# Two attentions rebuilt: values as the stationary operand, heads in pairs, probabilities divided on GpSimd

**Profiler page.** The page is one execution under the profiler, slowest core; times in us unless marked ns, Lnnn a source line. Parts: engine busy times, 40 slices in busy tenths (PEclk is TensorE's granted clock), DMA queues, the critical chain, the costliest instruction groups (busy, mean ns, idle before and its releaser), DMA issues.

```text
span 2131.0 us, 21529 instructions
## 1 busy us (share of the span) xinstructions
PE 1817.9 (85%) x9073; PEld 1231.1 (58%) x9073; DVE 883.1 (41%) x1249; ACT 531.7 (25%) x875; POOL 136.7 (6%) x120
## 2 busy tenths in 40 slices
PE   4886999899999979499886888897689989998993
PEld 3664457688888846255665776685354444444440
DVE  6653552654355257144566555444341111111112
ACT  2221322443244143134354221122121111111110
POOL 0000000010010000300001221200000000000000
PEclk8986559999999999655898988997889999999997
DMA  9551002213412400800110000000529999999994
GB/s 358 207 206 65 0 1 80 80 34 95 158 60 68 159 0 0 188 1 1 59 61 0 1 1 1 1 1 6 236 80 366 393 392 396 379 396 394 395 382 178
DMA packets 120148, 313.19 MB, mean 147 GB/s; under 512 B 25712, under 2 KB 73712, under 8 KB 92272
## 3 DMA queue, kind: packets, MB, share of 16 engines
q1 hardware_dynamic: 101424, 235.59, 30.2%
q10 hardware_dynamic: 14016, 71.96, 8.3%
q0 software_dynamic: 4608, 4.21, 0.6%
HBM read 305.44 MB, written 18.87 MB: 152 GB/s over the span
## 4 chain that ended last, share of the span: by engine, by line
PE 75%; DVE 13%; ACT 5%; DMA 3%; issue 2%; SPq 1%; ACTq 1%; POOL 0%; DVEq 0%; POOLq 0%
PE bank L2146 11%; PE bank L146 9%; PE bank L148 9%; PE bank L147 9%; PE bank L2095 6%; PE bank L2164 5%; PE bank L1582 5%; PE bank L788 4%; PE bank L799 2%; PE bank L812 2%; PE bank L424 1%; PE bank L1672 1%; PE bank L1671 1%; DVE dn_c L1708 1%; DMA weight_ring<-mod_w_dram 1%
## 5 line engine op out<-in xcount | busy, mean ns | idle before, releaser
L2146 PE MATMUL bank<-weight_ring,residual_T 128*64 128x512 f32 x768 | 230.1, 603 | 1.0 <-DVE indices L2342 1.0
L2391 DVE COPY y<-bank 128x512 f32<-128x512 f32 x32 | 22.1, 692 | 331.3 <-PE bank L2164 331.3
L2146 PEld LDWEIGHTS bank<-weight_ring,residual_T 128*64 128x64 f32 x768 | 69.9, 138 | 135.3 <-issue 130.4
L146 PE MATMUL bank<-mlp_hT_hi,w_mlp_hi 128*128 128x512 f32 x352 | 138.4, 393 | 9.7 <-DVE mlp_hT_lo L455 9.7
L147 PE MATMUL bank<-mlp_hT_lo,w_mlp_hi 128*128 128x512 f32 x352 | 137.8, 391 | 0.0
L148 PE MATMUL bank<-mlp_hT_hi,w_mlp_lo 128*128 128x512 f32 x352 | 137.7, 391 | 0.0
L349 DVE TENSOR_TENSOR w_mlp_lo<-weight_ring,w_mlp_hi 128x1024 fp32r<-128x1024 f32 (+1 forms) x60 | 79.8, 1332 | 133.9 <-ACT w_mlp_hi L342 133.9
L146 PE MATMUL bank<-hT_hi,w_hi 128*128 128x512 f32 (+2 forms) x272 | 115.4, 424 | 21.1 <-DVE w_lo L349 9.0
L349 DVE TENSOR_TENSOR w_lo<-weight_ring,w_hi 128x1024 fp32r<-128x1024 f32 x60 | 72.7, 1223 | 115.2 <-ACT w_hi L342 115.2
L2164 PE MATMUL bank<-expert_down,hidden 128*64 128x512 f32 x512 | 115.4, 593 | 0.5 <-ACT hidden L2450 0.5
L2146 PE MATMUL bank<-expert_up,residual_T 128*64 128x512 f32 x256 | 115.0, 603 | 0.0
(11 more groups left out here) (413 smaller groups left out, 3442.7 us busy)
## 6 DMA issues: line engine op xcount, KB each, us to landing
expert_down<-w_down_dram ACTq DMA_DIRECT2D x64, 1024.0 KB, 13.4
weight_ring<-w_gate_dram SPq DMA_DIRECT2D x48, 1024.0 KB, 6.0
weight_ring<-w_up_dram SPq DMA_DIRECT2D x48, 1024.0 KB, 9.3
weight_ring<-mod_w_dram SPq DMA_DIRECT2D x12, 2048.0 KB, 10.9
weight_ring<-w_in_dram SPq DMA_DIRECT2D x11, 2048.0 KB, 10.6
weight_ring<-ffn_up_dram SPq DMA_DIRECT2D x20, 1024.0 KB, 7.7
expert_up<-w_gate_dram SPq DMA_DIRECT2D x16, 1024.0 KB, 12.7
expert_up<-w_up_dram SPq DMA_DIRECT2D x16, 1024.0 KB, 17.1
```

The source lines that it names most:

```text
L146: t.do.matmul(out, lhs[0], rhs[0], start=first, stop=False)
L2146: last = t.do.matmul(bank[half * CAP:(half + 1) * CAP, :], src[:, k, at:at + CAP], sides[half][:, k], start=k == 0, stop=k == DC - 1)
```

**Timings so far.**

| | before |
|---|---|
| median of 3 runs | 2131.73 us (2130.89 to 2136.71) |
| the profiled execution | 2132.83 us, span 2131.0 us |
| TensorE matmul busy | 1817.9 us (85%) |
| VectorE / ScalarE / GpSimd busy | 883.1 / 531.7 / 136.7 us |
| mean granted TensorE clock | 0.874 |
| DMA, mean over the span | 147 GB/s |

**Task.**

```python
# first block: causal "forgetting" attention; F = cumsum(log_sigmoid(forget logit))
s = einsum('bqhd,bkhd->bhqk', q * Dh**-0.5, k) + F[t] - F[s]
s = where(qpos >= kpos, s, -inf)
o = einsum('bhqk,bkhd->bqhd', softmax(s, -1), v)
x = x + g1 * (concat(o, pool) @ w_out)
...
# second block: neighbourhood attention (a bias table with a window mask in the kernel)
logits = einsum(q_row, k_win) * Dh**-0.5 + bias
o = einsum(softmax(logits), v_win)
attn = rms_norm(o, attn_out_g)          # over all 512 channels of a token
dn = bidirectional_gated_deltanet(...)
x = x + concat(attn, dn) @ w_out
```

**Patch.** The units are reordered: a pair of heads, then the query tile, then the head of the pair. The two scores of a pair of heads are issued one behind the other, on rows 0 to 63 and 64 to 127 of TensorE, into two of four banks. In the first attention the causal mask is no longer added by VectorE but as one more matmul (identity by mask) per unit. VectorE takes the reciprocal of each unit's sum, and GpSimd multiplies the unit's probabilities by it ahead of the transposes. The values (128 by 64) are now the stationary operand and the turned probabilities stream, so that the output comes out channel by token, and the turn of the rows with its copy falls away. There are six buffers for probabilities and four for turned ones instead of three and three. The second attention's norm over channels is now made in the DeltaNet stage: GpSimd squares the output, TensorE sums the squares with a matrix of ones, ScalarE takes a root, VectorE the reciprocal and the products. Lines removed are left out here where the code above shows them.

```diff
@@ -740,161 +740,143 @@
...
+UNITS = [(i, h) for pair in range(HEADS // 2) for i in range(TT) for h in (2 * pair, 2 * pair + 1)]
+PAIRS = len(UNITS) // 2
+PROBS, TURNED = 6, 4
 class Attention:
...
+    def __init__(self, m, first, name, qkv, probs_at, turned_at, causal):
         self.m, self.first, self.causal = m, first, causal
         self.qT, self.kT, self.vt = qkv
...
+        self.probs = [m.place(f"{name}_probs{i}", probs_at + i * T, T) for i in range(PROBS)]
+        self.turned = [m.place(f"{name}_turned{i}", at, T) for i, at in enumerate(turned_at)]
         self.neg_max, self.total, self.inverse = (m.tiny(TT, HEADS) for _ in range(3))
...
+    def width(self, n):
+        return (UNITS[n][0] + 1) * P if self.causal else T
+    def copied(self, n):
+        return self.m.sem["turned_a" if n % 2 else "turned_v"], (self.first + n) // 2 + 1
+    def chunk(self, pair):
+        sem = self.m.sem["row_lo" if self.causal else "attended"]
+        return sem, pair + 1, self.m.bank[6 + pair % 2]
     def tensor(self, t):
...
+        for step in range(PAIRS + 3):
+            if step < PAIRS:
+                self.score(t, 2 * step)
+            if 3 <= step:
+                self.values(t, step - 3)
+            if 2 <= step < PAIRS + 2:
+                self.turn(t, 2 * step - 4)
+                self.turn(t, 2 * step - 3)
     def score(self, t, n):
...
+        m, S = self.m, self.m.sem
+        i, w = UNITS[n][0], self.width(n)
+        if n >= 4:
+            t.wait_ge(S["logits"], self.first + n - 2)
+        for half in range(2):
+            h = UNITS[n + half][1]
+            rows = slice(64 * half, 64 * half + 64)
+            last = t.do.matmul(m.bank[(n + half) % 4][:, 0:w], self.qT[rows, h // 2, i * P:(i + 1) * P], self.kT[rows, h // 2, 0:w],
+                               start=True, stop=not self.causal)
+            if not self.causal:
+                last.then_inc(S["scores"], 1)
+        if self.causal:
+            for half in range(2):
+                t.do.matmul(m.bank[(n + half) % 4][:, i * P:w], m.c("ident"), m.c("causal"), start=False, stop=True).then_inc(S["scores"], 1)
     def turn(self, t, n):
         m, S = self.m, self.m.sem
...
+        t.wait_ge(S["scaled"], self.first + n + 1)
+        if n >= 2:
+            t.wait_ge(*self.copied(n - 2))
+        for j in range(self.width(n) // P):
+            last = t.do.transpose(m.bank[4 + n % 2][:, j * P:(j + 1) * P], self.probs[n % PROBS][:, j * P:(j + 1) * P], m.c("ident"))
         last.then_inc(S["turned"], 1)
...
+    def values(self, t, pair):
+        m, S = self.m, self.m.sem
+        i, h = UNITS[2 * pair]
+        chunk = h // 2
+        for half in range(2):
+            t.wait_ge(*self.copied(2 * pair + half))
+        if i == 0 and chunk >= 2:
+            t.wait_ge(*self.chunk(chunk - 2)[0:2])
+        o = self.chunk(chunk)[2]
+        tiles = self.width(2 * pair) // P
+        for j in range(tiles):
             for half in range(2):
...
+                last = t.do.matmul(o[half * DH:(half + 1) * DH, i * P:(i + 1) * P], self.vt[:, j, (h + half) * DH:(h + half + 1) * DH],
+                                   self.turned[(2 * pair + half) % TURNED][:, j * P:(j + 1) * P], start=j == 0, stop=j == tiles - 1)
+                if j == tiles - 1:
+                    last.then_inc(S["values"], 1)
+    def vector(self, v, logits, finish):
+        m, S = self.m, self.m.sem
+        for n in range(len(UNITS) + 11):
             if n < len(UNITS):
                 i, h = UNITS[n]
...
+                p, w = self.probs[n % PROBS], self.width(n)
                 v.wait_ge(S["scores"], self.first + n + 1)
...
+                if n >= PROBS:
+                    v.wait_ge(S["turned"], self.first + n - PROBS + 1)
+                logits(v, i, h, m.bank[n % 4], p, self.first + n)
+                v.do.tensor_reduce(self.neg_max[:, i, h:h + 1], p[:, 0:w], AXIS_X, ALU.max, negate=True).then_inc(S["neg_max"], 1)
+            if 1 <= n <= len(UNITS):
+                i, h = UNITS[n - 1]
+                v.wait_ge(S["probs"], self.first + n)
+                v.do.reciprocal(self.inverse[:, i, h:h + 1], self.total[:, i, h:h + 1]).then_inc(S["inverse"], 1)
+            if n % 2 and 0 <= n - 5 < len(UNITS):
+                self.copy_turned(v, n - 5, v.do.tensor_copy)
+            if n >= 15 and (n - 15) % 8 == 0:
+                finish(v, (n - 15) // 8)
+    def copy_turned(self, e, n, copy):
+        w = self.width(n)
+        e.wait_ge(self.m.sem["turned"], self.first + n + 1)
+        if n >= TURNED:
+            e.wait_ge(self.m.sem["values"], self.first + n - TURNED + 1)
+        copy(self.turned[n % TURNED][:, 0:w], self.m.bank[4 + n % 2][:, 0:w]).then_inc(self.copied(n)[0], 1)
+    def scalar(self, a, finish):
+        m, S = self.m, self.m.sem
+        for n in range(len(UNITS) + 11):
             if n < len(UNITS):
                 i, h = UNITS[n]
...
+                p = self.probs[n % PROBS][:, 0:self.width(n)]
                 a.wait_ge(S["neg_max"], self.first + n + 1)
                 a.do.activation(p, p, ACT.Exp, bias=self.neg_max[:, i, h:h + 1], scale=1.0,
                                 accum_out=self.total[:, i, h:h + 1]).then_inc(S["probs"], 1)
...
+            if n % 2 and 0 <= n - 4 < len(UNITS):
+                self.copy_turned(a, n - 4, lambda out, bank: a.do.activation(out, bank, ACT.Copy))
+            if n >= 14 and (n - 14) % 8 == 0:
+                finish(a, (n - 14) // 8)
+    def gpsimd(self, g):
+        S = self.m.sem
+        for n in range(len(UNITS)):
+            i, h = UNITS[n]
+            p = self.probs[n % PROBS][:, 0:self.width(n)]
+            g.wait_ge(S["inverse"], self.first + n + 1)
+            g.do.tensor_scalar(p, p, self.inverse[:, i, h:h + 1], None, ALU.mult).then_inc(S["scaled"], 1)
 def wide_split(m, name, at, chunks):
...
@@ -939,19 +920,27 @@
         t.wait_ge(S["F_rows_v"], 4)
         t.wait_ge(S["F_rows_a"], 4)
         self.core.tensor(t)
...
+        ready = lambda k: [(S["row_lo"], min(k + 1, TT)), (S["misc_free"], MISC.index("pool3") + 1)]
         for n in range(PIECE_OUT, PIECE_OUT + DC):
             piece_by_columns(t, m, n, self.mixed, ready)
...
+    def logits(self, v, i, h, bank, p, u):
+        S = self.m.sem
         n = (i + 1) * P
         v.wait_ge(S["F_rows_a"], 4)
...
+        v.do.scalar_tensor_tensor(out=p[:, 0:n], in0=bank[:, 0:n], scalar=self.m.F[:, i, h:h + 1], in1=self.F_rows[:, h, 0:n],
                                   op0=ALU.add, op1=ALU.add).then_inc(S["logits"], 1)
...
+        v.wait_ge(S["logits"], u + 1)
+    def finish_low(self, v, k):
+        S = self.m.sem
+        v.wait_ge(S["row_hi"], k + 1)
+        v.do.tensor_tensor(self.out[1][:, k, :], self.core.chunk(k)[2], self.out[0][:, k, :].bitcast(F32), ALU.subtract).then_inc(S["row_lo"], 1)
+    def finish_high(self, a, k):
+        S = self.m.sem
+        a.wait_ge(S["values"], 8 * (k + 1))
+        a.do.activation(self.out[0][:, k, :], self.core.chunk(k)[2], ACT.Copy).then_inc(S["row_hi"], 1)
     def vector(self, v):
         m, S = self.m, self.m.sem
...
@@ -1149,8 +1138,9 @@
         self.n_m = 2 * WIN_H - 2
         self.table = [shaped(m.place(f"rpb_table{h}", 19456 + h * self.n_m * GRID, self.n_m * GRID), self.n_m, GRID)
                       for h in range(HEADS)]
...
+        self.core = Attention(m, len(UNITS), "attend2", (self.qT, self.kT, self.vt), 26624, (29696, 30208, 18432, 18944), False)
+        m.attended_raw = shaped(m.place("attended_raw", 8192, 4 * T), 4, T)
+        m.attended_square = [m.place(f"attended_square{k}", at, T) for k, at in enumerate((19456, 19968, 18432, 18944))]
         self.q_gain = m.tiny(1)
     def sync(self, s):
@@ -1174,6 +1164,18 @@
             g.wait_ge(S["rpb_in"], 32 * HEADS)
             g.do.tensor_tensor(self.table[h], self.table[h], m.c("window").unsqueeze(1).to_broadcast([P, self.n_m, GRID]),
                                ALU.add).then_inc(S["table"], 1)
+        self.core.gpsimd(g)
+        for k in range(4):
+            g.wait_ge(S["attended"], k + 1)
+            if k >= 2:
+                g.wait_ge(S["values"], 2 * len(UNITS))
+            raw = m.attended_raw[:, k, :]
+            g.do.tensor_tensor(m.attended_square[k], raw, raw, ALU.mult).then_inc(S["attended_square"], 1)
+    def keep(self, v, k):
+        S = self.m.sem
+        v.wait_ge(S["values"], len(UNITS) + 8 * (k + 1))
+        v.do.tensor_copy(self.m.attended_raw[:, k, :], self.core.chunk(k)[2]).then_inc(S["attended"], 1)
     def tensor(self, t):
         m, S = self.m, self.m.sem
...
@@ -1361,13 +1364,19 @@
         t.wait_ge(S["logits"], 2 * len(UNITS))
         t.wait_ge(S["turned_v"], len(UNITS))
         t.wait_ge(S["turned_a"], len(UNITS))
             else:
                 piece_by_rows(t, m, n, m.hT2, ready, 2)
+            if n == PIECE_DN + 1:
+                bank = misc_begin(t, m, "attended")
+                for k in range(4):
```

(78 more changed lines are left out.)

30 lines of the change are left out of this document (2 added, 28 removed).

**Effect.** Faster: a run takes 4.2% less time than it did.

| | before | after |
|---|---|---|
| median | 2132.69 us (4 runs, 2130.89 to 2136.71) | 2044.49 us (4 runs, 2043.97 to 2045.31) |
| ratio | | 0.9584, 95% interval 0.9568 to 0.9601 |
| span of the profiled execution | 2131.0 us | 2042.2 us |
| mean granted TensorE clock | 0.874 | 0.915 |
| TensorE / VectorE / ScalarE / GpSimd busy | 1817.9 / 883.1 / 531.7 / 136.7 us | 1711.1 / 873.9 / 522.0 / 224.9 us |

A forecast was written before the change was run, and what follows sets the result against it. The prediction took TensorE to bound both attentions, at granted clocks of 0.50 and 0.53. Savings of 16 us in the first and 26 in the second, less 4 in the DeltaNet stage, made 38 us: 2092 us, between 2045 and 2113.

The forecast's parts named there:

- Overlap of the scores: Both attentions: two scores over 64 rows each, side by side on two row halves, overlap, taking off 30 and 22 us.
- Values: Both attentions: values as weights stream as many columns as before, so they were given little gain.
- The mask: First attention: mask matmuls add about 14 us, a third of a 16.6 us group's rate over 32 units.
- The 8 us for rows in each attention: Both attentions: turning and normalising rows falls away with its waits, saving about 8 us in each.
- The clock: Both attentions: clock might rise to 1.0, making VectorE the limit and the time about 2050 us; chance one in three.
- The likeliest case: Whole kernel: savings of 16 and 26 us in the attentions, 4 us lost in DeltaNet, 38 us less, 2092 us.
- GpSimd's division: Both attentions: dividing 512 columns takes GpSimd 1.2 us, scaled from 2.08 us for 896, below 3 us a unit.
- The tables ahead of the divisions: Second attention: GpSimd finishes eight tables, 16.3 us, before dividing; six units' scores done ahead, some 12 us of 38 lost.
- DeltaNet stage: DeltaNet stage: four more float32 matmuls on a busy TensorE cost 4 us.

**Why the forecast went the right way and fell short.**

**The main cause: two scores side by side, and the clock that they bring.** Undoing nothing but the adjacency of the two scores of a pair took the changed kernel back to 2136.7 us, no different from before (ratio 1.0017, 0.9984 to 1.0051). Adding that adjacency to the kernel before, with the banks and the buffer of probabilities that it needs and nothing else, made it 2063.7 us, 69.8 less. The deeper buffers aren't the cause: the kernel with the scores apart kept them. So this one part carries the gain, and the values as weights, the rows no longer turned and the new place of the norm add some 19 us to it; without it they brought nothing. One thing that they take away is seen in the kernel before with pairs: at the end of each of three rows of its second attention TensorE stood idle for 3.58 us, and ran the next pair's scores at the low clock, the first time in part (1.81 us), then wholly (2.08).

**Overlap of the scores: right.** The forecast said that two scores on 64 rows each would run together. One alone took 2.07 us at the low clock before, two side by side take 2.08. Its ground was weaker than its result: it pointed to the values' matmuls, which contract over all 128 rows and so say nothing of two halves of the rows.

**Values: small, as forecast. The mask: mis-sized.** With the scores apart and the clock at 0.50 a pair of 512 keys of the second attention took 7.81 us against 8.20 for two units before. The mask matmuls of the first attention were put at 14 us, as a third of the rate of a group of eight scores of 16.6 us; that rate gives 22 us for 32 of them (16.6 / 8 / 3 x 32). At the low clock one by itself took 0.72 us, which makes 23 us, and two in a row 1.15, which makes 18. In the changed kernel, mostly at the high clock, all took 13.4 us: the 14 came out near by a clock that the sum hadn't assumed. The 8 us for rows in each attention weren't measured apart.

**The clock: this step failed.** The likeliest case was put at the old clock, and its sum was 16 us from the first attention, 26 from the second and 4 back, 38 in all (which from 2131.7 us gives 2093.7; the 2092 forecast is 1.7 less). The clock went from 0.50 to 1.00 some seven microseconds after the first attention's first score (221.7 to 229), and in the second with the first steady pairs. In the second it stayed; in the first it fell back for about three microseconds and again near the end. The first attention gave 36.8 us and the second 59.0. The forecast had this case as one in three, at about 2050 us, with VectorE as the limit; it came out at 2044.5, just under the low end of 2045, and with VectorE as the fullest engine of the second attention (33.9 of 36 us). How the 88 us part into overlap and clock isn't measured for the changed kernel itself, since no run kept its order at the low clock. For the second attention an estimate from rows: the stage took 131.4 us with the scores apart at 0.50 (865.8 to 997.2), and thirteen of its sixteen pairs would each save 2.0 us by overlap, which gives 105; measured are 78.5. So there about half is clock. The kernel before with pairs agrees: two units of 512 keys took 8.20 us before, a pair about 6.2 at the low clock (an estimate from the starts of its parts) and 3.84 at the high one. For the clock by itself: the kernel before with a filler matmul in every unit ran a unit in 5.25 us in stretches at 0.50 and in 2.88 in stretches at 1.00.

The profile before could have carried more weight for that case. TensorE was busy 90.4 of the first attention's 93.0 us, all at 0.50, and a change in how the matmuls share the array could move just that. The Trainium skill ("TensorE: Matmul & The Clock Gate", What's actually happening) has the clock released by the engine's activity. By busy time as the trace counts it, this case doesn't agree: 97% busy stayed at 0.50, and the changed kernel, busy in 47.4 of 57 us, has 0.89 on the mean. What it is in the order that lifts the clock stays open. The mean clock of whole executions was 0.91 or more in every one with adjacent scores and 0.892 or less in every one without. But adjacent scores in the kernel before ran at 0.50 for their first 24 us, the changed kernel with the scores apart went to 1.00 in the first attention of one execution, and filler on all 128 rows lifted the clock only in parts of one attention.

**GpSimd's division: mis-sized, and harmless all the same.** Dividing 512 columns was put at 1.2 us, scaled from a two-operand row, and called harmless below 3 us a unit. It takes 1.56 us. The line of the trace for it in the changed kernel (least, median and most ns; first and last start):

```profile
L879 POOL TENSOR_SCALAR attend_probs<-attend_probs,small x64: 602/1562/1567, 224.9 to 921.2; 128x512 f32<-128x512 f32 x40, 128x128 f32<-128x128 f32 x8, 128x256 f32<-128x256 f32 x8, 128x384 f32<-128x384 f32 x8
```

With the clock up a unit takes 1.9 us (866.9 to 927.5 us for 32 units), still more than 1.56. With the second attention's division left out, a steady pair took the same 3.7 us as with it.

**The tables ahead of the divisions: right.** GpSimd masks all eight bias tables of the second attention, 16.3 us, before it divides the first unit. VectorE did six units, and its next one started 11.4 us later (860.2 to 871.6 us), as the forecast's 12 says. Leaving out the second attention's division made the kernel 10.2 us faster (2035.8 against 2045.95 on the same chip) and the stage 11.0 us shorter, and 10.9 of these are its first transposes coming earlier: 7.0 us after the first table instead of 17.9. Mixing tables and divisions doesn't win that back: the first transposes came 10.5 us earlier, but the stage ended only 3.8 us earlier. The 16.3 us of tables and 49.6 of divisions stayed GpSimd's to do, and done side by side with the units they filled it (9.00 of 9 us), so that then GpSimd was the limit.

**DeltaNet stage, where the second attention's norm is now made: 4 us forecast, 6.0 measured** from its first matmul to the turn of its keys.

**What to carry to other kernels.**

Where matmuls contract over 64 rows, issue those of the two row halves one directly behind the other: here that, with the banks and the buffer it needs, was worth 69.8 us in the old kernel. Read the granted clock of each stage before summing: a stage that is full and at 0.50 may give back far more than the work taken away, so price the case at both levels, and recheck which engine bounds it at the high one. Ask of a helper engine two things: whether it keeps the pace (here 1.56 us in a unit of 1.9, so it did), and what stands in its queue ahead of its first piece of work (here 16.3 us of tables, worth 11 us). When it is nearly full, another order of the same work wins little; 3.8 us here.

**What the hardware showed beside that.**

GpSimd multiplied by one scalar per partition more slowly than by scalars spread out as a second operand. The changed kernel's division (one tensor, one scalar per partition) takes 602 ns for 128 columns and 1562 for 512. The kernel before has a two-tensor multiply of 512 columns by spread scalars in its DeltaNet stage (busy us, mean ns of one):

```profile
L1843 POOL TENSOR_TENSOR qkvT<-k_tok,small 128x512 f32<-128x512 f32 x4 | 4.3, 1088 | 0.0
```

1088 ns, a third less. The Trainium skill ("GPSIMD Engine Reference", Engine selection) has GpSimd about half as fast as VectorE on two inputs and roughly at line rate on one; in these two groups the one with one input is the slower. Whether the two-operand form would do as well in the attention wasn't tried.

The clock in the attentions can vary from one execution to the next: with the scores apart, eight executions of the same program spread over 2115.35 to 2145.17 us with mean clocks of 0.892 to 0.874, while the changed kernel's first four lie within 1.4 us.
